# Activated conditioning rows made once and loaded by broadcast, with one more slot in the ring of modulation columns

## The edit

Silu(c), which the kernel has already made for the first stage as columns over 128 partitions, is turned by two transposes on TensorE, copied by VectorE and stored to DRAM by a ScalarE-issued DMA, once, before the first stage. Each of the ten loads then reads a quarter of these two rows with a partition stride of zero into all 128 partitions, and no tanh, multiply or halving follows. Two of the four pauses in the static order of each quarter go with them. The ring of modulation columns has four slots, and one more load is issued ahead. The host no longer prepares the broadcast copy of c.

```diff
-MODRING = 3
+MODRING = 4
 def whole(self):
         self.do("steps")
+        self.do("silu_turn")
         self.first_stage()
 def modulation(self):
                 self.do("silu_load", row, q, i)
                 yield
                 yield
-                for s in range(2):
-                    self.do("silu_tanh", row, s)
-                    yield
-                    self.do("silu_row", row, s)
 # TensorE
+        def silu_turn():
+            tb = banks[5]
+            for s, n in seen.new(at("silu"), tb.claim("silu_turn")):
+                e.wait_ge(s, n)
+            for s_ in range(2):
+                done = e.transpose(tb[0:KT, s_ * P:(s_ + 1) * P], silu_c[:, :, s_], ident)
+            done.then_inc(*modulation_turned.tick(("silu_turned",)))
 # VectorE
-        def silu_row(row, stream):
-            words = silu_rows[:, stream, :]
-            for s, n in seen.new(at("silu_row_tanh", row, stream)):
-                e.wait_ge(s, n)
-            e.scalar_tensor_tensor(out=words, in0=mod_junk, scalar=1.0, in1=words, op0=ALU.add, op1=ALU.mult).then_inc(
-                *modulation_scaled.tick())
-            e.wait_ge(*modulation_scaled.last())
-            e.tensor_scalar(words, words, 0.5, None, ALU.mult).then_inc(*modulation_scaled.tick(("silu_row", row, stream)))
+        def silu_turn():
+            for s, n in seen.new(at("silu_turned")):
+                e.wait_ge(s, n)
+            e.tensor_copy(rows_buf[0][0:KT, 0:2 * P], banks[5][0:KT, 0:2 * P]).then_inc(
+                *modulation_scaled.tick(("silu_kept",), ("free", "silu_turn")))
         def mod_piece(i, l, j, first, row, with_ctx):
-            for s, n in seen.new(at("mod_in", i), at("silu_row", row, 1)):
+            for s, n in seen.new(at("mod_in", i), at("silu_row", row)):
 # ScalarE
+        def silu_turn():
+            for s, n in seen.new(at("silu_kept")):
+                e.wait_ge(s, n)
+            e.dma_start(A["silu_rows"].rearrange("s (k p) -> k s p", p=P),
+                        rows_buf[0][0:KT, 0:2 * P].rearrange("k (s p) -> k s p", p=P)).then_inc(
+                *silu_stored.tick(("silu_stored",)))
         def silu_load(row, q, i):
-            for s, n in seen.new(at("mod_read", i - 1) if i else START):
-                e.wait_ge(s, n)
-            e.dma_start(silu_rows, A["c_rows"][q]).then_inc(*rows_loaded.tick(("c_row", row)))
-
-        def silu_tanh(row, stream):
-            for s, n in seen.new(at("c_row", row), at("silu_row", row, 0) if stream else START):
-                e.wait_ge(s, n)
-            e.activation(mod_junk, silu_rows[:, stream, :], ACT.Tanh, scale=0.5).then_inc(
-                *tables_made.tick(("silu_row_tanh", row, stream)))
+            for s, n in seen.new(at("silu_stored"), at("mod_read", i - 1) if i else START):
+                e.wait_ge(s, n)
+            e.dma_start(silu_rows, bc(A["silu_rows"][:, q * QUARTER:(q + 1) * QUARTER], 0, (P, 2, QUARTER))).then_inc(
+                *rows_loaded.tick(("silu_row", row)))
```

More of the change, by code:

```diff
@@ L1453, in down @@
                 done.then_inc(*products_done.tick(("used", m), *[("down", c)] * (f == FT - 1)))
-        tasks = dict(begin=begin, mod_products=mod_products, mod_turn=mod_turn, x_turn=x_turn, normed_turn=normed_turn,
+        tasks = dict(begin=begin, silu_turn=silu_turn, mod_products=mod_products, mod_turn=mod_turn, x_turn=x_turn, normed_turn=normed_turn,
                      mixed_turn=mixed_turn, products=products, turn_heads=turn_heads, scores_diff=scores_diff, scores=scores,
@@ L2168, in vector_program @@
         tasks = dict(begin=begin, low=low, scale_rows=scale_rows, rows_scaled=rows_scaled, ssm_parameters=ssm_parameters, tables_end=tables_end,
-                     x_turn=x_turn, mod_turn=mod_turn, normed_first=normed_first, normed_first_split=normed_first_split, silu_row=silu_row, mod_piece=mod_piece, mod_scale=mod_scale, mod_gate=mod_gate,
+                     x_turn=x_turn, mod_turn=mod_turn, normed_first=normed_first, normed_first_split=normed_first_split, silu_turn=silu_turn, mod_piece=mod_piece, mod_scale=mod_scale, mod_gate=mod_gate,
                      normed_turn=normed_turn, normed_split=normed_split, mixed_turn=mixed_turn, bias_mask=bias_mask, lambda_sums=lambda_sums, lambda_made=lambda_made,
@@ L2192, in build @@
         loading(n) for n in ("stream_kept", "meta_loaded", "ssm_loaded", "final_loaded"))
-    rows_loaded = loading("rows_loaded")
+    rows_loaded, silu_stored = loading("rows_loaded"), loading("silu_stored")
     trig_loaded = [loading(f"trig{i}_loaded") for i in range(TRIGS)]
@@ L2648, in scalar_program @@
                      tables_end=tables_end, x_turn=x_turn, normed_first=normed_first, normed_first_split=normed_first_split,
-                     silu_load=silu_load, silu_tanh=silu_tanh, normed_turn=normed_turn, normed_split=normed_split, mixed_turn=mixed_turn,
+                     silu_turn=silu_turn, silu_load=silu_load, normed_turn=normed_turn, normed_split=normed_split, mixed_turn=mixed_turn,
                      load_layer_consts=load_layer_consts, lambda_exp=lambda_exp, copy_heads=copy_heads, square_heads=square_heads, keep_v=keep_v,
@@ L2937, in lay_out @@
         "w_mod_cols": f["w_mod"].transpose(0, 2, 1).reshape(DEPTH, MOD_BLOCKS, P, 4, QUARTER).transpose(0, 1, 3, 2, 4),
-        "c_rows": np.broadcast_to(np.stack([f["c"][0], f["c_ctx"]]).reshape(2, 4, QUARTER).transpose(1, 0, 2)[:, None],
-                                  (4, P, 2, QUARTER)),
         "w_in": np.stack([moving(w, INC) for w in f["w_in"]]),
@@ L2963, in scratch_tensors @@
 def scratch_tensors(nc):
-    shapes = {"kept_stream": (P, LT, D), "trig": (SJ, P, 2, T2)}
+    shapes = {"kept_stream": (P, LT, D), "trig": (SJ, P, 2, T2), "silu_rows": (2, D)}
     return {n: nc.dram_tensor(n, shape, F32, kind="Internal").ap() for n, shape in shapes.items()}
```

## The program it belongs to

```python
silu_c, silu_cc = silu(c), silu(c_ctx)          # 2048 values each
for l in range(2):
    shift, scale, gate = split(silu_c @ w_mod[l] + b_mod[l], 3)        # w_mod[l]: 2048 x 6144
    shift_c, scale_c, gate_c = split(silu_cc @ w_mod[l] + b_mod[l], 3)
    n = rms_norm(h, g) * (1 + scale) + shift    # likewise for the context
    ... y = attention(n @ w_in[l]) @ w_out[l]
    h = h + gate * rms_norm(y, g2)
```

## The kernel as it stood

| what | value |
|---|---|
| median of 3 runs | 3088.93 us |
| span of the profiled execution | 3086.5 us |
| its engines, busy over the span | TensorE 2915.4 us (94%), VectorE 1935.7 us (63%), ScalarE 1165.1 us (38%), GpSimd 347.8 us (11%) |
| DMA | 484.79 MB, mean 157 GB/s |
| TensorE busy, 0 to 240 us | 208.95 us |
| TensorE busy, 240 to 1275 us | 961.24 us of 1035 |
| TensorE busy, 1275 to 3086 us | 1745.19 us of 1811 |

### Its profile

The page is one execution under the profiler, slowest core; times in us unless marked ns, Lnnn a source line. Parts: engine busy times, 40 slices in busy tenths (PEclk is TensorE's granted clock), DMA queues, the critical chain, the costliest instruction groups (busy, mean ns, idle before and its releaser), DMA issues. The chain is left out here.

```text
span 3086.5 us, 40408 instructions
## 1 busy us (share of the span) xinstructions
PE 2915.4 (94%) x15557; PEld 2360.9 (76%) x15557; DVE 1935.7 (63%) x3401; ACT 1165.1 (38%) x1870; POOL 347.8 (11%) x317
## 2 busy tenths in 40 slices
PE   7989899999989997999999999989999999999998
PEld 2447687787768776768777778765789999999887
DVE  3237777676777867462545657885866666666444
ACT  3233332323323235242433443233254444444443
POOL 5760000000000000000000004542400000000000
PEclk9989999999999998999999999985899999999999
DMA  9846245353344565432333444420344555555554
GB/s 337 281 143 229 99 142 188 110 167 113 106 150 162 196 220 201 143 111 95 123 109 110 146 157 152 133 87 22 100 150 151 191 182 181 185 189 181 194 191 154
DMA packets 154593, 484.79 MB, mean 157 GB/s; under 512 B 17168, under 2 KB 18192, under 8 KB 153232
## 3 DMA queue, kind: packets, MB, share of 16 engines
q1 hardware_dynamic: 144576, 448.33, 42.8%
q10 hardware_dynamic: 9824, 33.88, 2.9%
HBM read 469.03 MB, written 13.11 MB: 156 GB/s over the span
## 5 line engine op out<-in xcount | busy, mean ns | idle before, releaser
L1493 DVE TENSOR_TENSOR split_weights<-common,split_weights 128x1024 fp32r<-128x1024 f32 x644 | 797.5, 1247 | 618.8 <-ACT split_weights L2217 563.6
L2217 ACT ACTIVATE split_weights<-common 128x1024 fp32r<-128x1024 f32 x644 | 671.1, 1052 | 801.5 <-PE bank L1169 764.9
L1167 PE MATMUL bank<-split_weights,features 128*128 128x512 f32 x1920 | 804.2, 419 | 51.7 <-DVE split_weights L1493 18.6
L1169 PE MATMUL bank<-split_weights,features 128*128 128x512 f32 x1920 | 757.9, 395 | 0.0
L1168 PE MATMUL bank<-split_weights,features 128*128 128x512 f32 x1920 | 756.9, 394 | 0.0
L1167 PEld LDWEIGHTS bank<-split_weights,features 128*128 128x128 f32 x1920 | 366.3, 191 | 163.4 <-issue 49.8
L1169 PEld LDWEIGHTS bank<-split_weights,features 128*128 128x128 f32 x1920 | 365.2, 190 | 80.2
L1168 PEld LDWEIGHTS bank<-split_weights,features 128*128 128x128 f32 x1920 | 366.5, 191 | 78.1 <-issue 11.3
L1167 PE MATMUL bank<-ffn_input_split,split_weights 128*128 128x256 f32 (+1 forms) x1376 | 389.1, 283 | 0.8 <-issue 0.8
L1616 DVE CUSTOM_DVE_ANT_0 common<-first_block_work,common 128x512 f32<-128x512 f32 x448 | 336.1, 750 | 85.2 <-DMA first_block_work<-w_mod_cols 67.4
L1169 PE MATMUL bank<-ffn_input_split,split_weights 128*128 128x256 f32 (+1 forms) x1376 | 388.2, 282 | 0.0
(11 more groups left out here) (295 smaller groups left out, 3395.5 us busy)
## 6 DMA issues: line engine op xcount, KB each, us to landing
common<-w_in SPq DMA_DIRECT2D x260, 512.0 KB, 3.3
common<-w_up SPq DMA_DIRECT2D x172, 512.0 KB, 4.3
first_block_work<-w_mod_cols SPq DMA_DIRECT2D x256, 256.0 KB, 3.7
common<-w_out SPq DMA_DIRECT2D x104, 512.0 KB, 3.3
common<-w_down SPq DMA_DIRECT2D x84, 512.0 KB, 3.3
old_stream<-w_mod SPq DMA_DIRECT2D x64, 512.0 KB, 5.1
trig<-common ACTq DMA_DIRECT2D x32, 272.0 KB, 4.7
second_block_work<-trig SPq DMA_DIRECT2D x32, 272.0 KB, 3.0
```

What stands on the lines that cost most here:

```text
L1167: e.matmul(out_ap, xs[0], ws[0], start=first, stop=False)
L1169: return e.matmul(out_ap, xs[0], ws[1], start=False, stop=last)
L1493: e.tensor_tensor(lo, raw, hi.bitcast(F32), ALU.subtract).then_inc(*low_done.tick(("lo", m)))
L2217: e.activation(split_slots[:, 0, i, 0:words], raw_slots[:, m % RAW, 0:words], ACT.Copy).then_inc(*high_done.tick(("high", m)))
```

## Measured

The kernel now needs 1.1% less time.

The changed kernel takes 3052.11 us (median of 4 runs, 3051.67 to 3052.64) against 3089.79 us before: a ratio of 0.9885, 95% interval 0.9868 to 0.9902. One of ten executions with the rows alone (3878.48 us) and one of four with row work back on VectorE (3280.23 us, the only one of its kernel that was profiled) ran at a lower granted clock, 0.682 and 0.823, and are left out of the ratios.

A forecast was written before the change was run, and what follows sets the result against it. TensorE was taken to set the time, with about 74 us idle between 240 and 1275 us. A fifth of its four largest waits, about 7 us, off 3089 us gave 3082 us, range 3072 to 3089 us.

The forecast's parts named there:

- its 74 us of idle time there: TensorE between 240 and 1275 us: busy 961.24 of 1035 us, so about 74 us idle is all the change can win.
- ring waits: VectorE waiting for column loads: the fourth slot gives each load more lead and should remove most of 67.4 us.
- late VectorE work: TensorE's waits on weight halves, turned features and softmax results, where VectorE's row of work is late, can shrink in part.
- the start-up cost: At the start: two small transposes, a copy and a store added, under 1 us on TensorE's path.
- the share that reaches TensorE: Of 36 us in TensorE's four largest waits a fifth, about 7 us, comes off the time.
- 70 to 90 us on VectorE: Time VectorE gets back in the 1035 us stretch, from removed row operations and ring waits; little of it on the path.
- the four largest TensorE waits: Between 240 and 1275 us, on ScalarE and VectorE results: 12.1, 9.4, 7.8 and 7.1 us.
- The one place it looked at, near 1135 us: TensorE ran on through a ScalarE stall there, taken to show that little of the freed time lies on the path.
- the row work: Row operations removed: together 22 us from VectorE, about 13 us from ScalarE, besides ScalarE's 27.4 us wait for row loads.
- its strongest way to the other side: Late broadcast loads stop VectorE 3 us more at each of ten quarters, moved steps meet worse: about 3092 us.

The follow-up runs named there:

- the rows alone: The changed kernel with three ring slots (MODRING = 3) in place of four, rows still made once and loaded by broadcast: 3086.32 us, ratio 0.9996.

## Looking back

### Why the prediction was wrong

**The cause.** The fourth slot in the ring of modulation columns makes the whole measured gain: put alone into the kernel before, it gave a ratio of 0.9879 (0.9858 to 0.9900), the full change 0.9885 (0.9868 to 0.9902). With three slots VectorE stood 67.4 us waiting for columns; with the fourth alone 3.2 us, at the same median landing time of 3.7 us from the issue. The loads waited for had been held up in SyncE's queue behind a weight load and landed 5.6 us after their slot came free, where three slots left about 4.5 us and four leave 6.2. In the projections VectorE is given about 5.66 us of work in each 5.44 us of TensorE's, so what it loses there makes it late at the next work on the heads or softmax, where ScalarE and then TensorE wait for it. At one such place VectorE reached the scores at 541.86 us before and at 526.43 with the fourth slot alone, and TensorE's wait of 6.73 us was gone.

**What held.** The prediction had TensorE set the time, the modulation's stretch of 240 to 1275 us as the place, and its 74 us of idle time there as the limit: 30.4 of the 35.7 us between the two traces were won by the matmul that stood at 1265.7 us. It had the fourth slot take away most of VectorE's 67.4 us of ring waits: 13.2 us were left. And it named late VectorE work as the way in which the gain comes through, and the start-up cost as small: the first scores of the change come 1 us earlier than before.

**The step that failed** is the share that reaches TensorE. The prediction freed 70 to 90 us on VectorE, held that little of that lies on the path because weight halves are made several pieces ahead, and took a fifth of the four largest TensorE waits, 7 us. The one place it looked at, near 1135 us, was a stall of ScalarE at a row, and TensorE did run on through that one. But the weight halves aren't what TensorE waits for at the jumps: it waits for the softmax, or for a bank that the work on the heads has yet to empty. Neither is made ahead, and both stand behind all of VectorE's backlog. The four largest waits fell by 12 us (36.4 to 24.4) and not by 7, and all of TensorE's waits in that stretch by 31 us (74 to 43), most of it outside the four. The fourth slot alone took 64 us of waits off VectorE and 38 us off the time, so some 0.6 of what VectorE lost reached the end, five times the 7 us that were taken. With 22 us of work put back on VectorE alone, and none on ScalarE, the kernel was 11 to 14 us slower than the change, in the same direction and of the same order.

**The step that hid behind it** is the row work. The prediction added its 22 us on VectorE and 27.4 us of ScalarE's waiting to what is freed. Made once and loaded by broadcast, with three slots, it gave nothing: 0.9996 (0.9987 to 1.0006). The diff also drops two of four pauses per row, twenty places in which VectorE had no modulation step, and that gave back all that the row work freed: with those pauses kept, the same kernel with three slots took 3061.61 us and not 3086.32, and with four slots 3035.34 and not 3052.11. The prediction had this as its strongest way to the other side, VectorE waiting at each quarter and the steps meeting worse, but took it to be worth 3 us a quarter at worst and tied it to the load. The cost came back as waiting: with three slots and the pauses dropped VectorE waited 96 us for columns and rows, with the pauses kept 71 us, and the time differs by 25 us. With four slots and the pauses put ahead of the load, where they give it no lead, the kernel still took 3038.96 us, so it is the places and not the lead. That they are VectorE's room to catch up is the likely reason, not a tested one. The ScalarE stalls aren't where the measured gain comes from: with the fourth slot alone ScalarE still waited 39 us at the rows.

**What stays open.** How the jumps split between idle time and TensorE's clock was read at two places only: a mean clock of 0.93 in the 20 us behind the vanished 6.73 us wait, against 1.00 with four slots, and 0.81 against 0.91 in the 36 us around the longest wait. Whether the ScalarE stalls cost something on their own was not run, nor whether three slots would do if the column loads stood ahead of the weight loads. The 5 us that the change's trace gains behind the modulation were not followed; with the fourth slot alone that trace gained 1 us there.

### What to carry to other kernels

Before calling an engine with idle time harmless, add up what its sequence gives it in each stretch against the time that the bottleneck takes for that stretch: at 63% busy over the span, VectorE was given 5.66 us of work per 5.44 us in the projections, and some 0.6 of the waiting there was passed on (38 us of 64), to an engine that waited for something else. Size a ring by the time from a slot's coming free to the landing in it, and not from the issue: the landing of 3.7 us hid another 1.5 us behind a weight load in the same queue, and all the waiting was for loads held up there. Empty places in a static order may be slack that some engine lives on (here twenty of them were worth 12 to 25 us); count them as part of a change that deletes them, and time its parts apart, since here one part gave all and another nothing, while with the pauses kept both paid.

### What the runs showed of the hardware

A load of 512 KB that reads two pieces of 2 KB in DRAM for all 128 partitions landed in 4.8 to 10.2 us, 6.1 at the median; the same bytes laid out contiguously took 3.1 to 8.3 us in the kernel before, 4.5 at the median. It reads 4 KB of distinct data, and was no faster for it.
